# The second norm stored in blocks of contiguous columns, and a scatter that goes round over four PSUM banks

**Trace summary.** How to read it: one execution, slowest core, us unless ns; L and a number is a source line. 1 busy time by engine, 2 the same in 40 slices (tenths; PEclk the granted TensorE clock), 3 DMA queues, 4 the chain that set the end, 5 groups by cost and what they waited for, 6 DMA issues and landing times.

```text
span 1446.2 us, 14163 instructions
## 1 busy us (share of the span) xinstructions
PE 1374.1 (95%) x5759; PEld 687.7 (48%) x5759; DVE 327.3 (23%) x590; ACT 178.9 (12%) x361; POOL 34.0 (2%) x37
## 2 busy tenths in 40 slices
PE   6999995898979999999999999999999999999998
PEld 3445454674465535535354453535445353543533
DVE  1065004303131221312122121212222121131213
ACT  3120222210110101001010000101001010100101
POOL 3000004000000000000000000000000000000000
PEclk9999997999969999999999999999999999999999
DMA  8221430122744898999999999999999999999993
GB/s 304 88 88 59 149 116 0 61 99 111 334 185 160 363 391 372 424 389 401 410 382 431 386 425 381 384 424 387 423 389 426 380 386 429 381 426 389 417 387 123
DMA packets 46543, 443.26 MB, mean 307 GB/s; under 512 B 5123, under 2 KB 6923, under 8 KB 21166
## 3 DMA queue, kind: packets, MB, share of 16 engines
q1 hardware_dynamic: 42080, 434.93, 72.7%
q10 hardware_dynamic: 3198, 4.89, 1.0%
q0 software_dynamic: 1232, 2.97, 0.7%
HBM read 439.24 MB, written 3.53 MB: 306 GB/s over the span
## 4 chain that ended last, share of the span: by engine, by line
PE 79%; DVE 2%; DMA 1%; ACT 1%; issue 1%; DVEq 0%; SPq 0%; POOL 0%; PEldq 0%
PE bank L1441 31%; PE bank L1481 16%; PE bank L1393 13%; PE bank L1420 6%; PE bank L1337 3%; PE bank L1277 3%; PE bank L1427 2%; PE bank L1357 1%; DMA wpool<-in_w_pool 1%; PE bank L1490 1%; PE bank L1289 1%; PE bank L1259 0%; PE bank L1258 0%; DMA ring<-in_w_out 0%; ACT logit L600 0%
## 5 line engine op out<-in xcount | busy, mean ns | idle before, releaser
L1441 PE MATMUL bank<-near,xT 128*64 128x512 f32 x1280 | 337.9, 594 | 3.3 <-PE bank L1481 3.3
L1441 PE MATMUL bank<-ring,xT 128*64 128x512 f32 x768 | 226.0, 595 | 6.4 <-PE bank L1481 6.4
L1393 PE MATMUL bank<-pick,h 128*128 128x128 f32 x768 | 187.7, 403 | 2.7 <-DVE pick L984 2.7
L1393 PEld LDWEIGHTS bank<-pick,h 128*128 128x128 f32 x768 | 185.2, 334 | 3.2 <-DVE pick L984 3.2
L1441 PEld LDWEIGHTS bank<-near,xT 128*64 128x64 f32 x1280 | 109.2, 137 | 150.5 <-issue 149.4
L1481 PE MATMUL bank<-near,aT 128*64 128x512 f32 x656 | 171.7, 601 | 1.8 <-DVE aT L1036 1.8
L994 DVE TENSOR_TENSOR x<-x,bank 128x512 f32<-128x512 f32 x102 | 70.2, 688 | 425.6 <-PE bank L1420 424.3
L1087 PE MATMUL bank<-ring,hT 128*128 128x512 f32 (+1 forms) x384 | 159.1, 574 | 0.4 <-PE bank L1087 0.3
L1441 PEld LDWEIGHTS bank<-ring,xT 128*64 128x64 f32 x768 | 69.8, 137 | 147.6 <-issue 146.6
L1087 PEld LDWEIGHTS bank<-ring,hT 128*128 128x128 f32 x384 | 72.3, 190 | 83.2 <-issue 79.2
L1481 PE MATMUL bank<-ring,aT 128*64 128x512 f32 x368 | 106.3, 595 | 0.0
(11 more groups left out here) (249 smaller groups left out, 787.8 us busy)
## 6 DMA issues: line engine op xcount, KB each, us to landing
near<-in_w_gate_up SPq DMA_DIRECT2D x80, 2048.0 KB, 13.0
ring<-in_w_gate_up SPq DMA_DIRECT2D x48, 2048.0 KB, 13.6
near<-in_w_down SPq DMA_DIRECT2D x41, 2048.0 KB, 13.5
ring<-in_w_down SPq DMA_DIRECT2D x21, 2048.0 KB, 11.2
ring<-in_w_in SPq DMA_DIRECT2D x16, 1024.0 KB, 7.9
ring<-in_w_out SPq DMA_DIRECT2D x4, 1024.0 KB, 6.0
ring<-in_w_down SPq DMA_DIRECT2D x4, 1024.0 KB, 10.8
ring<-in_cache_k SPq DMA_DIRECT2D x2, 1024.0 KB, 6.7
```

The source lines that it names most:

```text
L1393: last = T.matmul(bank[6 + half][:, c * P:(c + 1) * P], h2[:, t, 4 * half + c::KC], pick[:, t, :, :].rearrange("p a s -> p (a s)"), start= ...
L1441: last = T.matmul(bank[n][64 * a:64 * a + 64, :], xT[:, w, 64 * a:64 * a + 64], slot_of(k + a, first)[:, 2 * FF * r + 512 * n:2 * FF * r + ...
```

**Starting point.**

- time, median of 3 runs: 1447.45 us (1445.21 to 1450.32)
- time of the profiled execution: 1448.01 us
- its span, first to last instruction: 1446.2 us
- TensorE (PE) busy: 1374.1 us, 95% of the span
- LDWEIGHTS (PEld): 687.7 us, 48%
- VectorE (DVE): 327.3 us, 23%
- ScalarE (ACT): 178.9 us, 12%
- DMA, mean over the span: 307 GB/s
- TensorE's granted clock, mean: 0.977 of 2.4 GHz

**Reference program.**

```python
h2 = rmsnorm(x, norm2_g)
x = x + moe_ffn(h2, ...)        # 384 tokens

# moe_ffn: 32 experts, the best 4 of them for each token
logits = h2 @ w_router + b_router
top_val, top_idx = lax.top_k(logits, 4); gates = softmax(top_val)
# for each expert e, on the rows of its tokens:
gu = xe @ w_gate_up[e] + b_gate_up[e]             # 1024 x 2048
a = g * sigmoid(1.702 * g) * (u + 1.0)            # g, u: the clamped halves of gu
ye = a @ w_down[e] + b_down[e]                    # 1024 x 1024
# and the rows, times their gates, are added up for each token
```

**Modification.** Two things. `h2` is written in another order of its columns: the columns of one block of the gather (c, c+8, ...) now lie side by side, 128 in a row. VectorE's instruction reads `x` and `g2row` as before and writes with a step of 128 columns. All that read `h2` (the router's transposes and the gather) read the same values, from a contiguous run. And the scatter's six matmuls go over the banks 6, 7, 4, 5, 6, 7 in place of 6, 7, 6, 7, 6, 7.

```diff
@@ second_norm, VectorE
-                V.scalar_tensor_tensor(h2[:, t, :], x[:, t, :], rsx[:, t:t + 1], g2row[:], ALU.mult, ALU.mult).then_inc(h2_ready, 1)
+                V.scalar_tensor_tensor(h2[:, t, :].rearrange("p (c q) -> p q c", c=KC), x[:, t, :].rearrange("p (q c) -> p q c", c=KC),
+                                       rsx[:, t:t + 1], g2row[:, :].rearrange("p (q c) -> p q c", c=KC), ALU.mult, ALU.mult).then_inc(h2_ready, 1)
@@ turn, VectorE
-                    add_rows(nth(6, q + 1), q // 2, q % 2, 6 + q % 2, y_added)
+                    add_rows(nth(6, q + 1), q // 2, q % 2, 4 + (q + 2) % 4, y_added)
@@ transposes for the router, TensorE (two places alike)
-                    T.transpose(bank[c][:, t * P:(t + 1) * P], h2[:, t, c::KC], ident)
+                    T.transpose(bank[c][:, t * P:(t + 1) * P], h2[:, t, c * P:(c + 1) * P], ident)
@@ gather, TensorE
-                        last = T.matmul(bank[6 + half][:, c * P:(c + 1) * P], h2[:, t, 4 * half + c::KC],
+                        last = T.matmul(bank[6 + half][:, c * P:(c + 1) * P], h2[:, t, (4 * half + c) * P:(4 * half + c + 1) * P],
                                         pick[:, t, :, :].rearrange("p a s -> p (a s)"), start=(t == 0), stop=(t == NT - 1))
@@ combine, TensorE
-                        if q >= 2:
-                            pe.wait_ge(y_added, nth(6, q - 1))
-                        T.matmul(bank[6 + q % 2][:, :], back[:, t, :], y[:, 512 * h:512 * h + 512],
+                        if q >= 4:
+                            pe.wait_ge(y_added, nth(6, q - 3))
+                        T.matmul(bank[4 + (q + 2) % 4][:, :], back[:, t, :], y[:, 512 * h:512 * h + 512],
                                  start=True, stop=True).then_inc(y_part, 1)
```

More of the change, by code:

```diff
@@ L1349, in _ @@
                 for t in range(2 if c < 6 else 0, NT):
-                    last = T.transpose(bank[c][:, t * P:(t + 1) * P], h2[:, t, c::KC], ident)
+                    last = T.transpose(bank[c][:, t * P:(t + 1) * P], h2[:, t, c * P:(c + 1) * P], ident)
                 last.then_inc(h2_turned, 1)
```

**Predicted.** TensorE was taken as the bound, with the transfers taking over after the change. Last byte at 1350.7, plus 0.4, 16.1 and 0.6, gave a span of 1367.8 us and a forecast of 1369 us, range 1354 to 1394.

**After the run.** Run time went down by 5.1%.

| | before | after |
|---|---|---|
| time, median of 4 runs each | 1447.89 us (1445.21 to 1450.32) | **1374.6 us** (1373.19 to 1375.3) |
| ratio | | 0.9493, 95% interval 0.9474 to 0.9512 |
| span of the profiled execution | 1446.2 us | 1373.3 us |

The forecast was 1369 us, with a range of 1354 to 1394. The profile is read in the same order as that of before.

The account below looks back on a forecast made before the run.

Parts of the forecast that it names:

- The gather's pace: Gather halves within the turns: 112 ns per row, 2.7 us in place of 5.7, so 6.0 us less per turn.
- The first gather: Gather ahead of the first scatter, begun at half clock: 11.74 us before, to end 3.5 us earlier.
- The scatter: Scatter matmuls over four banks: 5.36 us in place of 5.73, so 0.37 us less per turn.
- The write of `h2`: VectorE's write with a step, 1.28 us per tile before: 0 to 3.2 us more per tile, 0.6 taken once.
- Where it stops: Later turns: TensorE needs 56.0 us, transfers 58.9, so TensorE waits about 2.9 us per turn; last byte at 1350.7.
- no dip is left: DMA during the turns: after one dry spell of about 3 us early on, its share never falls again.
- The end: From the last gate-up pair to down's first step 20.0 us, 0.4 us past the last byte, then 16.1 us more.
- The gather's new pace hardly matters for this: Gather within the turns: TensorE's turn stays under 58.9 us as long as a row takes less than 174 ns.
- the DMA keeps up: Rival for the turns: transfers keep pace, TensorE's gains count in full, 99 us, giving 1348 us; chance 4%.
- The clock fell: Rival for the turns: waits lower TensorE's clock; three falls per turn in ten turns cost 22 us, 1391; chance 5%.
- slower than the kernel before: Rival: TensorE's clock stays low for long after each wait, making the program 55 us longer, 1502 us; chance 2%.
- The step was the cause: Gather loads: the column step sets their pace; the rival denied this, leaving the scatter's 6 us, 1441 us, chance 3%.

Follow-up runs that it names:

- the series of steps: Changed kernel with h2 columns 2 or 4 apart, beside the layouts with steps 1 and 8: 1376.59 us at 2, 1435.63 us at 4.
- the halved transfers: Weight transfers from the third turn on, but the last two units, bring half their bytes: changed kernel 1346.25 us, kernel before 1447.6 us.
- The quarter more: Changed kernel with a quarter of each gather within the turns done twice, 12 rows more per turn: 1378.28 us.
- The half more: Changed kernel with the first half of each gather within the turns done twice, 24 rows more per turn: 1385.7 us.
- twice the gather: Changed kernel with both halves of each gather within the turns done twice, 48 rows more per turn: 1424.44 us.
- the kernel with a third of the gather: Changed kernel whose gathers within the turns take only the first of three tiles of tokens: 1373.81 us.

**Why the prediction was right, and where it was off.**

**The gather's pace: right.** 112 ns per row was taken from plain matmuls of the attention; 2.68 us for 24 rows is 112 ns. The first gather was put at 8.2 us and took 8.16 (below). That the step of the weights is the cause, the prediction could only argue from one row for and one against; the series of steps shows it, and the halved transfers and the first gather take the DMA out as a cause. The Trainium skill's rule of lines of 16 bytes (page "Advanced Engine Details and Errata", section "Memory Cachelines"), which asks for two hits per line, fits all four layouts. The transposes, which spoke against it, do pay in the load (193 ns before, 140 now, medians) but hardly in the pace (12 rows in 1.58 us before, 1.50 now). The transposes of `gu`, whose loads have a step of 16 bytes too and take 214 ns, also advance by 120 ns (8 rows in 0.96 us). Why transposes don't pay in the pace is not shown by any run here.

**The scatter: right.** 5.35 us against 5.36, and worth some 5.5 us alone, against 6 worked out; with the gather it only lengthens TensorE's waits.

**The write of `h2`: 0.70 us per tile**, between the bounds of 0 and 3.2. Only the third tile's stood on the path, as argued: TensorE waits 2.8 us for it where it waited 2.1. So 0.7 us reached the path, where the sum has 0.6; the 0.6 was a guess within wide bounds, and that it came so near is luck.

**Where it stops: right in kind, and 5.5 us short in the sum.** The span was put at 1367.8 us and is 1373.3. The terms, with the chain at the start of the turns

```profile
434.92 8.16 PE bank L1394 x48
443.08 7.02 PE bank L1442 x32
450.10 5.35 PE bank L1421 x12
```

the chain in the last turn

```profile
1310.41 28.22 DMA near<-in_w_gate_up
1338.64 0.14 issue
1338.77 6.23 PE bank L1442 x28
...
1350.15 7.09 PE bank L1482 x32
```

two longer stretches

```profile
498.00:566.00 68.00, 66.87 (x316) 27.81 (x313) 15.29 (x26) 6.92 (x14) 0.00 (x0) 1.00 0.99 412
1338.64:1358.00 19.36, 17.40 (x85) 7.29 (x87) 7.75 (x13) 3.19 (x6) 0.00 (x0) 1.00 0.84 354
```

and the end of the transfers in stretches of 2 us:

```profile
1350.00:1352.00 2.00, 1.85 (x10) 0.71 (x12) 1.93 (x5) 0.63 (x1) 0.00 (x0) 1.00 1.02 426
1352.00:1354.00 2.00, 2.00 (x12) 0.64 (x10) 1.60 (x3) 0.00 (x0) 0.00 (x0) 1.00 0.88 356
1354.00:1356.00 2.00, 2.00 (x12) 0.72 (x10) 0.00 (x0) 0.00 (x0) 0.00 (x0) 1.00 0.46 193
1356.00:1358.00 2.00, 2.00 (x11) 0.65 (x9) 0.00 (x0) 0.25 (x1) 0.00 (x0) 1.00 0.16 66
1358.00:1360.00 2.00, 2.00 (x12) 0.71 (x10) 0.00 (x0) 0.24 (x1) 0.00 (x0) 1.00 0.00 0
```

The chain does not pass through the last byte but through the last pair of units for gate-up. It landed at 1338.6; by the sum it would have been 1350.7 - 19.6 = 1331.1, so it came 7.5 us late.

- **The start, 1.8 us.** The first gather began at 434.9, 1.9 us later than before (1.7 us were there already when the router's transposes began, from the part ahead of the second norm, which the change doesn't touch; the write of `h2` added 0.7, and the router's stretch gave 0.5 back). So the first slots came back at 450.1 and not at 448.3.
- **Dips in the second turn, some 2.4 us.** That "no dip is left" did not quite hold: 498 to 566 us gives 412 GB/s in place of 427. From there to 1340 us it is 428.
- **Engines that don't keep step, some 3.6 us.** The sum put this at nothing without a reason: it lets all sixteen DMA engines move one unit after the other, at their full rate to the end. When the last pair for gate-up had landed, four units, 8.4 MB, should have been left to move. From then on only 19.36 us of 354 GB/s, 6.9 MB, were moved, so 1.5 MB of the units behind the pair had come ahead of its last bytes, which at 427 GB/s is 3.6 us. The end shows the same: the share falls to 0.88, 0.46 and 0.16 over the last 6 us and the rate with it, as when some engines have run out and the others go on at their pace. The last byte came by 1358, not at 1350.7. (The three make 7.8 us for the 7.5; the difference is less than 427 or 428 GB/s make over 770 us.)
- **The end, 2.1 us less.** From the last pair to the end of down's first step it took 18.6 us, not 20.0, since down's first step took 7.09 us and not the 8.78 at a lower clock of the kernel before. The rest took 16.0 of 16.1, and the 0.6 for the write of `h2`, added there, had gone into the start. That the end came out shorter is luck: the misses would have added up to 7.5 us otherwise.

**The statement that failed** is "The gather's new pace hardly matters for this", up to a row of 174 ns and a turn of 58.9 us. With turns of 58.9 us the time was 1385.7, 11 us more. I had set a turn of TensorE against a turn of transfers; what counts is the whole of each. TensorE does sixteen turns, but nine units were loaded before its first, and so the transfers have fewer bytes to move beside them than sixteen turns' worth. Without a limit by transfers the changed kernel takes 1346.25 us, and the limited one 1374.6; the gap of 28 us over 15 turns is 1.9 us. So the bound lies at a mean turn of 56.2 + 1.9 = 58.1 us, a gather row of 112 + 1900/48 = 152 ns. The trace of the changed kernel gives the same: from the first slots, 450.1, to the last pair for gate-up, 1338.6, it is 888.5 us, in which TensorE has 15 turns to do and 5.35 + 64/92 of 19.89 = 19.2 us of the last, so 58.0 us a turn. This fits the series. The quarter more (57.5 us a turn) leaves the last pair where it was, at 1338.9. Its time is 1378.3, 4 us higher; of the 1.9 us in its profiled execution 1.7 are a fall of the clock behind the last wait for weights:

```profile
1339.04 7.93 PE bank L1442 x28
```

The half more gives 1346 + 15 x 2.7 = 1386.5 by TensorE's work (1385.7 measured), and twice the gather 1346 + 15 x 5.36 = 1426 (1424.4). From there back to the kernel before the line is straight: 15 x 6.4 us for turns of 62.6, 3.6 for the first gather and 1.7 for the slower step of down in its last turn make about 1447.5 (1447.9).

**The rivals.** That the DMA keeps up (1348) is what the halved transfers give, 1346.25, and only they. The clock fell in three turns of the changed kernel, and in the kernel with a third of the gather the mean clock over 300 us is 0.98, and neither time shows it: where TensorE waits again later, the wait takes it up. Behind the last wait nothing does, and a fall there costs its 1.7 us, as with the quarter more. No run became slower than the kernel before. The step was the cause.

**What to carry to other kernels.**

In plain 128 by 128 matmuls as here, a float32 operand that TensorE loads as weights costs 5% at a step of 8 bytes and doubles the time per row at 16 and 32, while the write with the step pays 0.7 us per tile, once; so the strided access belongs on the side that happens once. When one engine is busy 99% of the time, look at what is busy 94% behind it before counting the gain: here 94 us of gather and 6 us of scatter were saved on TensorE, and 73 us arrived. And compare the two bounds over the whole program, from the first byte that may move to the last that is needed, not by one period of the steady state.

**What was not expected of the hardware.**

- The price of the step is a jump and hardly a slope: loads of 197, 201, 329 and 334 ns at 4, 8, 16 and 32 bytes.
- VectorE pays for a scattered write too: 1024 float32 with a step of 512 bytes took 1988 ns against 1284, 0.69 ns more for each. Two elements side by side are enough to save it: in the kernels with a step of 2 and of 4 the same write goes in runs of 8 and 16 bytes, 256 elements in 480 ns and 512 in 748, which lie on one line with the contiguous 1024 in 1284 (about 1.05 ns for each and 212 per instruction).

```profile
L913 DVE SCALAR_TENSOR_TENSOR h<-x,small,g2row 128x256 f32<-128x256 f32 x12 | 5.0, 480 | 0.1
```

```profile
L913 DVE SCALAR_TENSOR_TENSOR h<-x,small,g2row 128x512 f32<-128x512 f32 x6 | 4.2, 748 | 0.1
```

- A DMA queue that is never empty held 428 GB/s from 566 to 1340 us, much as between the dips before, whether TensorE was busy 274 or 296 of 300 us beside it; but its last 6 us ran at a falling share, and a unit could land some 3.6 us later than the bytes moved by then would have allowed.
